# A one-core transformer layer: the number of credits with which TensorE starts on the experts' output banks, four or two

### What does this kernel compute?

```
def expert_choice_ffn(h, w_router, w_gate, w_up, w_down):
    cap = EC_FACTOR * n // N_EXPERTS
    aff = softmax(h @ w_router)
    vals, idx = lax.top_k(aff.swapaxes(1, 2), cap)      # each expert picks its tokens
    xs = h[idx]                                         # (16, cap, 2048)
    hid = silu(xs @ w_gate) * (xs @ w_up)               # (16, cap, 1024)
    ye = (hid @ w_down) * vals[..., None]               # (16, cap, 2048)
    return zeros.at[idx].add(ye)
```

### What was edited?

Two numbers change. The credits of `ye_ready` go from 4 to 2, and the value at TensorE's wait goes from 2e-2 to 2e.

```diff
-                  "mix_done": 2, "o_taken": TT, "ye_ready": 4, "ye_free": 1}
+                  "mix_done": 2, "o_taken": TT, "ye_ready": 2, "ye_free": 1}
...
             def expert(e, par, last_one):
                 a_, b_ = 4 * par, 4 - 4 * par
                 out = ps[0:CAP, :, :]
                 pe.wait_ge(S["xs_lo_done"], 2 * e + 2)
-                wait(pe, "ye_ready", 2 * e - 2)
+                wait(pe, "ye_ready", 2 * e)
```

### What does the profiler show before the change?

One profiled execution on the slowest core, in us unless ns is written; L12 is line 12 of the kernel. 1 busy time (PEld: TensorE's weight loads), 2 busy tenths in 40 slices (PEclk: granted clock), 3 DMA queues, 4 the chain that ended last, 5 costly groups with the idle time before them and its releaser, 6 DMA issues.

```text
span 3165.3 us, 42333 instructions
## 1 busy us (share of the span) xinstructions
PE 2932.0 (93%) x15733; PEld 2340.9 (74%) x15733; DVE 2113.0 (67%) x1745; ACT 1531.6 (48%) x1432; POOL 253.4 (8%) x285
## 2 busy tenths in 40 slices
PE   6899999998999999988999985699999999999993
PEld 2489999997888888878997875466666666666662
DVE  6637797794565655554333226788888888888885
ACT  5641212213444445553222123477777777777773
POOL 1000000001111111100000000000011000011100
PEclk9999999998999999998999995799999999999997
DMA  9647686683333333325433224799999999999995
GB/s 347 239 141 235 211 271 221 218 264 101 94 102 104 104 100 97 93 74 178 122 108 107 80 83 158 282 358 391 385 378 381 380 383 395 381 391 369 392 385 211
DMA packets 282353, 737.24 MB, mean 233 GB/s; under 512 B 18912, under 2 KB 183288, under 8 KB 217496
## 3 DMA queue, kind: packets, MB, share of 16 engines
q1 hardware_dynamic: 259232, 631.42, 54.8%
q0 software_dynamic: 20624, 89.12, 8.9%
q10 hardware_dynamic: 2432, 15.83, 1.2%
HBM read 680.05 MB, written 56.25 MB: 233 GB/s over the span
## 4 chain that ended last, share of the span: by engine, by line
PE 71%; DVE 13%; ACT 6%; issue 4%; DMA 4%; POOLq 0%; DVEq 0%; POOL 0%; ACTq 0%; SPq 0%
PE ps L381 15%; PE ps L382 15%; PE ps L383 15%; PE ps L1598 4%; PE ps L1599 4%; PE ps L1600 4%; DVE mod_acc L1181 3%; PE ps L1731 2%; PE ps L1733 2%; PE ps L1732 2%; PE ps L1523 2%; DVE w_lo L323 1%; DMA raw<-in_w_mod 1%; PE ps L1690 1%; DVE rsd L1319 1%
## 5 line engine op out<-in xcount | busy, mean ns | idle before, releaser
L348 DVE TENSOR_TENSOR we_lo<-raw,we_hi 128x2048 fp32r<-128x2048 f32 x384 | 876.2, 2290 | 141.5 <-ACT we_hi L343 140.4
L343 ACT ACTIVATE we_hi<-raw 128x2048 fp32r<-128x2048 f32 x384 | 736.9, 1920 | 287.5 <-PE ps L383 287.5
L1598 PE MATMUL ps<-hi,w_lo 128*128 128x320 f32 x2048 | 651.4, 318 | 9.1 <-DVE m_row L1202 5.2
L1599 PE MATMUL ps<-lo,w_hi 128*128 128x320 f32 x2048 | 637.3, 311 | 0.0
L1600 PE MATMUL ps<-hi,w_hi 128*128 128x320 f32 x2048 | 637.0, 311 | 0.0
L323 DVE TENSOR_TENSOR w_lo<-raw,w_hi 128x2048 fp32r<-128x2048 f32 (+1 forms) x168 | 314.7, 1884 | 301.6 <-ACT w_hi L314 295.4
L314 ACT ACTIVATE w_hi<-raw 128x2048 fp32r<-128x2048 f32 (+1 forms) x168 | 263.9, 1583 | 334.7 <-PE ps L383 207.9
L1598 PEld LDWEIGHTS ps<-hi,w_lo 128*128 128x128 f32 x2048 | 388.0, 189 | 29.3 <-issue 22.0
L381 PE MATMUL ps<-we_hi,xs_lo 128*80 128x512 f32 x1024 | 402.8, 393 | 2.2 <-DVE xs_lo L1454 2.2
L382 PE MATMUL ps<-we_lo,xs_hi 128*80 128x512 f32 x1024 | 403.2, 394 | 0.0
L383 PE MATMUL ps<-we_hi,xs_hi 128*80 128x512 f32 x1024 | 400.7, 391 | 0.0
(11 more groups left out here) (296 smaller groups left out, 3723.1 us busy)
## 6 DMA issues: line engine op xcount, KB each, us to landing
raw<-in_w_e_gate SPq DMA_DIRECT2D x128, 1024.0 KB, 7.1
raw<-in_w_e_up SPq DMA_DIRECT2D x128, 1024.0 KB, 7.4
raw<-in_w_e_down SPq DMA_DIRECT2D x128, 1024.0 KB, 12.0
raw<-in_w_in SPq DMA_DIRECT2D x144, 512.0 KB, 5.2
mod_raw<-in_w_mod SPq DMA_DIRECT2D x64, 1024.0 KB, 5.2
raw<-in_w_mod SPq DMA_DIRECT2D x64, 512.0 KB, 5.3
raw<-in_w_o SPq DMA_DIRECT2D x32, 512.0 KB, 4.6
d_proj<-stage POOLq DMA_DIRECT2D x32, 320.0 KB, 3.3
```

The source lines that it names most:

```text
L343: act.activation(we_hi[:, k % NEH, :], raw_slot(k), ACT.Copy).then_inc(hi_ready, 2)
L348: TTn(we_lo[:, k % NEH, :], raw_slot(k), we_hi[:, k % NEH, :].bitcast(F32), ALU.subtract).then_inc(lo_ready, 2)
L1598: pe.matmul(out, wl, hi[:, k, ms], start=(k % 16 == 0), stop=False)
L1599: pe.matmul(out, wh, lo[:, k, ms], start=False, stop=False)
```

### How fast was the old version?

| | us |
|---|---|
| median of three runs | 3169.55 |
| lowest and highest | 3167.05, 3170.27 |
| the profiled execution's own time | 3167.05 |
| its span, first to last instruction | 3165.3 |
| TensorE busy in the span | 2932.0 (93%) |
| VectorE busy | 2113.0 (67%) |
| ScalarE busy | 1531.6 (48%) |
| mean granted TensorE clock | 0.963 |

### What was predicted before the run?

TensorE was taken as the bound in the experts; 15 stops of 5.96 us plus 1.84 us of clock loss each, 117 us, gave 3287 us on the median. Forecast 3278 to 3301, stated range 3268 to 3304.

### Faster or slower?

Run time went up by 3.8%.

| | before | changed |
|---|---|---|
| median of the runs, us | 3168.30 (4 runs) | 3289.14 (4 runs) |
| lowest and highest | 3166.36, 3170.27 | 3284.79, 3290.68 |
| ratio, 95% interval | | 1.0379 (1.0362 to 1.0397) |
| the profiled execution's own time | 3167.05 | 3288.22 |
| its span | 3165.3 | 3286.4 |

The change makes the kernel 121 us slower; 3287 was forecast. In the changed kernel's page VectorE and ScalarE do the same work as before (2115.6 and 1533.3 us), and TensorE is busy 33 us longer with the same 15733 instructions, mostly because some of its matmuls now run at the lower clock.

What follows compares the result with a forecast made beforehand.

Steps and rivals of the forecast that it cites:

- What bounds the kernel: In the experts TensorE is the bound, busy 68.91 of 68.98 us; each microsecond it stops lengthens the program by one.
- The stop: At an expert's head TensorE waits for the previous expert's `ye`: 5.76 us plus 0.20 release, 5.96 us (5.9 to 6.2).
- Fifteen of them: `ye` is written 16 times and 15 have an expert behind them, so 15 stops.
- What is queued behind: Matmuls, splits and refills behind the wait: none gets late by it, and none can make up for the stop.
- The clock: After each stop TensorE's clock falls to half for a time, costing 1.84 us a stop (1.3 to 2.5), all 15 paying.
- The page's rule: Where TensorE waits long enough once per tile, every tile starts slowly: 15 x 1.84 us, not 1.84 in all.
- Rival A: At the expert boundaries the clock stays at 1.00 and only the stops remain: 89 us, 3259 us; chance 0.07.
- Rival B: Weight arrival sets TensorE's pace, so faster matmuls afterwards absorb the stop: 3169.5 us; chance 0.03 together with another rival.
- Rival C: Short transposes in mid-expert push the clock down a second time: another 28 us, 3315 us; chance 0.04.
- POOL: POOL's wait for `ye` keeps its meaning, its scatter is released by the same `ye`; its waits change little in kind.

Runs made afterwards that it cites:

- ye_first: Changed kernel (two credits) with both halves of `ye` taken ahead of unit 2 of the next expert, not behind it; 3253.01 us, ratio 1.0249.
- wait_alone: Kernel before, four credits kept, only TensorE's wait changed from 2e-2 to 2e; 3287.87 us, ratio 1.037.
- odd_only: Kernel before, four credits, TensorE's wait raised to 2e at odd experts only, 8 stops instead of 15; 3236.16 us, ratio 1.0209.
- unit_two: Kernel before, with TensorE also waiting at each expert's head until ScalarE has split unit 2 of that expert; 3210.12 us, ratio 1.0131.
- filled: As wait_alone, with 24 extra matmuls of 512 columns between the old wait (2e-2) and the new (2e); 3263.59 us, ratio 1.0294.
- ye_earlier: ye_first with VectorE's half of `ye` moved further, ahead of unit 1, ScalarE's still ahead of unit 2; 3196.74 us, ratio 1.0087.
- ye_first_four: Kernel before (four credits, wait 2e-2) with ye_first's order, `ye` ahead of unit 2; 3170.97 us, ratio 1.0007.

### Why was the prediction right, point by point?

- **What bounds the kernel.** Right. TensorE's stops came out in the time one for one: the sums of stops and slow starts from the timelines lie within 2 us of what the medians show, except in ye_first, whose profiled execution was its slowest (above).
- **The stop.** 5.96 us forecast, 6.00 measured. The chain kept its length. The release was 0.26 us in the loop, where 0.20 was taken between 0.16 and 0.47; it was 0.10 for the two experts behind the loop and 0.15 in the loop of wait_alone, so 0.20 was a fair middle and not a reading.
- **Fifteen of them.** Right, 13 by name and two without; 86 us of waiting were forecast, 87.6 found.
- **What is queued behind.** Right: no second wait appeared behind the head of an expert.
- **The clock.** The total was right, in part by luck. All 15 boundaries start slowly, as taken from the earlier trace rows. The price was 1.93 us each where 1.84 was forecast. What the prediction did not see is the pattern: the same idle time gives 7 slow matmuls and 12 in turn (13 at the first). The mean of five places elsewhere in the kernel lay near the mean of this pattern. It need not have: it is 2.44 in odd_only with the same stop, and 2.84 at most boundaries of ye_first with a shorter one. And the reading that 2.10 us of idle time leave the clock up rests on one row; the earlier trace rows has the opposite, a first matmul of 0.71 us after 2.22 us idle, where TensorE had waited 7.0 us shortly before. The forecast did not need that reading, the experiments unit_two and ye_first did, and missed there.
- **The page's rule.** That each long wait pays its own cold start (the Trainium skill, page "TensorE: Matmul & The Clock Gate", section "HAM oscillation — how this bites in real kernels") is what the runs show for the stops of about 3 us and more: 15 slow starts with 15 stops, 8 with 8.
- **Rival A** (the clock stays up, 3259) came true only when forced: filled has 3264 with the extra work at expert 0 in it.
- **Rival B** (absorbed). Wrong: the pace behind a slow start is the old one, 0.22 to 0.24 us a matmul.
- **Rival C** (a second fall in the middle). Wrong: in the changed kernel's timeline every matmul of a down projection, behind the transposes, runs at full pace. The "35 or so" transposes of the prediction are 24 an expert in the trace; nothing was worked out from that number.
- **POOL.** "Change little in kind" was too short. Its wait for `ye` grew, which costs nothing, but its scatter also got faster, below. The waits before and after:

```profile
POOL d_f L709 <- DVE ye L1492: 836.4, 16, 64.8
POOL d_f L709 <- DVE ye L1492: 1040.7, 16, 70.6
```

### What carries over to other kernels?

How many sets of output banks an engine may run ahead is worth the length of the whole chain to the last copy-out, not of the copy itself. Here that copy takes 1.27 us, but in the order of the program it stands behind a split on ScalarE and a low part on VectorE, and the stop is 6.0 us. If a set must be given up, first move the copy-out ahead of everything that isn't late, and look at what each engine has in hand at that very moment: two moved blocks took the price from 121 us to 27. And a stop of TensorE costs more than its own length where the clock falls in it; work thrown in to fill it can be cheaper than leaving it idle.

### What did the runs show of the hardware that I had not expected?

**The price of a slow start is not set by the length of the idle time.** After 5.85 us idle the start was slow for 3.0 or 5.1 us in turn (the changed kernel), after 5.75 us for 2.6 to 6.0 us (odd_only), after 3.1 us for 6.05 us at 12 of 15 boundaries (ye_first), after 2.15 us for about 3.5 us at 3 of 15 boundaries and for none at 12 (unit_two), and after 1.58 us never (ye_earlier). Nor need the clock be low when the matmuls start again: in ye_first it fell 1.0 to 1.2 us behind the restart at two boundaries, for 3.4 us, and in the kernel before, behind 3.39 us of idle time, the matmuls from 1454.10 on run at full pace for 1.0 us and only then slowly. What sets it beside the idle time the rows don't show, and it stays open. That it repeats from boundary to boundary where the distance of the boundaries is nearly constant (74.9 to 75.2 us at 12 boundaries of ye_first) is all that I can say.

**The scatter's issue on GpSimd depends on what VectorE does.** The instruction at L709 had a median of 4941 ns before and 1437 ns after, with nothing changed in it. Kernel before:

```profile
2363.38 2.28 DVE L348 TENSOR_TENSOR we_lo<-raw,we_hi 128x2048 fp32r<-128x2048 f32 x1
2364.29 4.94 POOL L709 DMA_INDIRECT d_f<-ye,sidx  x1 [50.92 <-DVE ye L1492]
...
2365.64 2.28 DVE L348 TENSOR_TENSOR we_lo<-raw,we_hi 128x2048 fp32r<-128x2048 f32 x1
2368.26 2.29 DVE L348 TENSOR_TENSOR we_lo<-raw,we_hi 128x2048 fp32r<-128x2048 f32 x1 [0.34 <-ACT we_hi L343]
...
3117.78 1.43 POOL L709 DMA_INDIRECT d_f<-ye,sidx  x1 [58.98 <-DVE ye L1492]
```

Changed kernel, where VectorE has nothing to do from 2398.85 on because TensorE has only just restarted:

```profile
2399.68 1.44 POOL L709 DMA_INDIRECT d_f<-ye,sidx  x1 [64.72 <-DVE ye L1492]
```

Before, it begins while VectorE is at a low part that another follows without a gap, and ends at 2369.23, 1.3 us behind the end of the second at 2367.92. In ye_first one low part is running when it begins, and it took 2.93 to 3.03 us and again ended 1.3 us behind the end of that. The last scatter of the kernel before (3117.78), with no low part beside it, took 1.43 us. So it looks as if it waited for VectorE's two-input instruction to end and then took most of its 1.4 us. A low part that begins 0.84 us after it (2450.53 in unit_two) leaves it at 1.44. One thing doesn't fit so simply: in ye_first_four a second low part follows the first without a gap as well, and there the scatter takes 2.99 us and ends 1.3 us behind the first. Why it waits for one low part there and for two in the kernel before stays open.

The Trainium skill (page "SBUF — State Buffer", section "Who interferes with whom") has a rule that fits: a VectorE instruction with both inputs in SBUF contends with a GpSimd instruction that reads SBUF, because its second input comes through a read interface that the two share. The same section reports a probe in which such an instruction did not hold up DMAs, and infers that making their descriptors needs the write side. Here the issue was held up, by 1.5 to 3.5 us; it is an indirect one, which also reads its row numbers (`sidx`) from SBUF. Every scatter of the ten traces either ends 1.3 to 1.4 us behind the end of a low part or took 1.43 to 1.50 us with none running when it began. That goes with the first rule, but no run took VectorE's instruction away by itself, so this cause is argued and not shown. It costs nothing here, since POOL has most of an expert's time for it.
